# A decoder layer's last residual: inverse root read from PSUM, additions split between GpSimd and VectorE

### What does this kernel compute?

```python
def rmsnorm(x, g):
    y = x * rsqrt(mean(x * x, axis=-1) + 1e-6)
    return y * g

x = x + gt_a * rmsnorm(mix, g_post_mix)
h = rmsnorm(x, g_pre_mlp) * (1.0 + sc_m) + sh_m
y = square(relu(h @ w_up)) @ w_down        # 2048 -> 8192 -> 2048
x = x + gt_m * rmsnorm(y, g_post_mlp)      # float32, (2048 tokens, 2048 features) per core
```

### What was edited?

The inverse roots stay in banks 0 and 1 instead of going to `accw` in SBUF. The unit of the closing work is now one column half of a block, 128 x 512: c = 0 to 31. VectorE multiplies all 32, with the root read from its bank. For every third one (c = 2, 5, ..., 29, ten in all) ScalarE copies the residual into one of banks 2 to 7, and VectorE adds it from there; the other 22 additions go to GpSimd, from SBUF. Left out here are renamings of semaphores and the wait of the late residual loads for the new readers.

```diff
-    POOL_ADDS = (0, 3, 6, 9, 12)
+    IN_BANK = [c for c in range(32) if c % 3 == 2]
+
+    def x_bank(c):
+        return bank[(2, 3, 4, 5, 6, 7)[IN_BANK.index(c) % 6]]
+
+    def x_sbuf(c):
+        return xlast[c // 2 % 12][:, c % 2, :]
+
+    def x_added(c):
+        return at("last", c) if c in IN_BANK else at("fin", "last", c)
...
     def mlp_scalar(act, square):
         for s in (10, 11):
-            root(s, bank[s - 10][:, :], accw[:, s - 10, :])
+            root(s, bank[s - 10][:, :], bank[s - 10][:, :])
+        for c in IN_BANK:
+            i = IN_BANK.index(c)
+            act.wait_ge(*x_in(c // 2))
+            if i >= 6:
+                act.wait_ge(*at("last", IN_BANK[i - 6]))
+            elif i >= 2:
+                act.wait_ge(*at("c11", NU - 1))
+            act.activation(out=x_bank(c)[:, :], in_=x_sbuf(c), func=AF.Copy).then_inc(*up("x_bank", c))
...
     def mlp_vector(dve):
-        for m in range(KC):
-            if m == 0:
-                for s in (10, 11):
-                    dve.wait_ge(*at("root", s))
-                dve.wait_ge(*at("scaled", NU - 1, "11"))
-            dve.tensor_tensor(out=y_at(m), in0=y_at(m), in1=accw[:, :, :], op=ALU.mult).then_inc(*up("rmul", m))
-            if m not in POOL_ADDS:
-                dve.wait_ge(*x_in(m))
-                dve.wait_ge(*at("rmul", m))
-                dve.tensor_tensor(out=y_at(m), in0=y_at(m), in1=xlast[m % 12], op=ALU.add).then_inc(*up("last", m))
+        dve.wait_ge(*at("root", 11))
+        dve.wait_ge(*at("scaled", NU - 1, "11"))
+
+        def add_bank(c):
+            b = y_at(c // 2)[:, c % 2, :]
+            dve.wait_ge(*at("x_bank", c))
+            dve.wait_ge(*at("rmul", c))
+            dve.tensor_tensor(out=b, in0=b, in1=x_bank(c)[:, :], op=ALU.add).then_inc(*up("last", c))
+
+        for c in range(32):
+            b = y_at(c // 2)[:, c % 2, :]
+            dve.tensor_tensor(out=b, in0=b, in1=bank[c % 2][:, :], op=ALU.mult).then_inc(*up("rmul", c))
+            if c - 1 in IN_BANK:
+                add_bank(c - 1)
...
     def mlp_gpsimd(pool, add):
-        for m in POOL_ADDS:
-            pool.wait_ge(*x_in(m))
-            pool.wait_ge(*at("rmul", m))
-            pool.tensor_tensor(out=y_at(m), in0=y_at(m), in1=xlast[m % 12], op=ALU.add).then_inc(*up("last_pool", m))
+        for c in range(32):
+            if c not in IN_BANK:
+                b = y_at(c // 2)[:, c % 2, :]
+                pool.wait_ge(*x_in(c // 2))
+                pool.wait_ge(*at("rmul", c))
+                pool.tensor_tensor(out=b, in0=b, in1=x_sbuf(c), op=ALU.add).then_inc(*up("fin", "last", c))
...
     def mlp_sync(sp):
         for m in range(KC):
-            sp.wait_ge(*(at("last_pool", m) if m in POOL_ADDS else at("last", m)))
+            sp.wait_ge(*x_added(2 * m))
+            sp.wait_ge(*x_added(2 * m + 1))
             sp.dma_start(out=T["outP"][2][:, m, :], in_=y_at(m)[:, 0, :]).then_inc(*up16(f"stored{m // 4}", 1, m, 0))
             sp.dma_start(out=T["outP"][3][:, m, :], in_=y_at(m)[:, 1, :]).then_inc(*up16(f"stored{m // 4}", 1, m, 1))
```

More of the change, by code:

```diff
@@ L1851, in extra @@
             for i in norm_in(n - 1):
-                act.wait_ge(*at("y2late", i))
+                act.wait_ge(*at("pool_mul", "h2", i))
                 act.activation(out=h2t[:, i, :], in_=Y[1][:, i, :], func=AF.Identity, bias=col(modT, 48 + i),
@@ L2066, in norm @@
                     pool.wait_ge(*at(f"x1s{i // 4}", 3))
-                pool.tensor_tensor(out=Y[1][:, i, :], in0=Y[1][:, i, :], in1=accs[1][:, :], op=ALU.mult).then_inc(*up("y2late", i))
+                pool.tensor_tensor(out=Y[1][:, i, :], in0=Y[1][:, i, :], in1=accs[1][:, :], op=ALU.mult).then_inc(*up("pool_mul", "h2", i))
         def finish(n):
@@ L2074, in finish @@
                     pool.wait_ge(*at("scaled", 63, "11"))
-                pool.tensor_tensor(out=b, in0=b, in1=accs[c % 2][:, :], op=ALU.mult).then_inc(*up("fin_mul", c))
+                pool.tensor_tensor(out=b, in0=b, in1=accs[c % 2][:, :], op=ALU.mult).then_inc(*up("pool_mul", "y", c))
                 pool.wait_ge(*at(xs_sem(c), "x1", c))
-                pool.wait_ge(*at("fin_mul", c))
+                pool.wait_ge(*at("pool_mul", "y", c))
                 pool.tensor_tensor(out=b, in0=b, in1=xs_of(c)[:, :], op=ALU.add).then_inc(*up("fin", c))
@@ L2154, in last_load @@
             if m >= 12:
-                sp.wait_ge(*(at("last_pool", m - 12) if m - 12 in POOL_ADDS else at("last", m - 12)))
+                for c in (2 * m - 24, 2 * m - 23):
+                    sp.wait_ge(*(at("x_bank", c) if c in IN_BANK else at("fin", "last", c)))
             for hf in range(2):
```

### What did one profiled run look like?

The page is one execution under the profiler, slowest core; times in us unless marked ns, Lnnn a source line. Parts: engine busy times, 40 slices in busy tenths (PEclk is TensorE's granted clock), DMA queues, the critical chain, the costliest instruction groups (busy, mean ns, idle before and its releaser), DMA issues.

```text
span 2850.4 us, 46167 instructions; the slowest of 8 cores (2845.2 to 2850.4 us)
## 1 busy us (share of the span) xinstructions
PE 2652.4 (93%) x14000; PEld 1264.0 (44%) x14000; DVE 1946.7 (68%) x3085; ACT 1018.1 (36%) x1672; POOL 608.6 (21%) x690
## 2 busy tenths in 40 slices
PE   3899999999999999889999999999899999999992
PEld 1456444565444444334444444444334444444441
DVE  1434664445555466998778778779888777777797
ACT  2212443655555344443141140244420421412441
POOL 1010110000001255654100000015554000000043
PEclk9999999999999999999999999999999999999996
DMA  9985655434437333455666565566767555555564
GB/s 217 206 137 120 111 97 99 80 71 73 81 67 140 83 119 119 153 121 103 133 109 129 105 128 102 89 142 133 178 146 151 88 89 86 86 89 89 112 125 162
DMA packets 100239, 332.67 MB, mean 117 GB/s; under 512 B 11776, under 2 KB 17152, under 8 KB 93472
## 3 DMA queue, kind: packets, MB, share of 16 engines
q0 software_dynamic: 58320, 211.97, 44.9%
q1 hardware_dynamic: 41680, 117.75, 12.7%
HBM read 496.47 MB, written 45.15 MB: 190 GB/s over the span
## 4 chain that ended last, share of the span: by engine, by line
PE 78%; DVE 8%; issue 5%; DMA 4%; ACT 3%; POOL 2%; DVEq 0%; ACTq 0%; SPq 0%; POOLq 0%
PE bank L1754 49%; PE bank L760 10%; PE bank L952 4%; PE bank L773 4%; DMA rmod<-wMA 3%; PE bank L893 2%; PE bank L874 2%; PE bank L894 2%; POOL acc L1456 2%; PE bank L939 1%; DVE bank L1314 1%; PE bank L845 1%; DVE ws L1705 1%; PE bank L726 1%; DVE y L2049 1%
## 5 line engine op out<-in xcount | busy, mean ns | idle before, releaser
L1754 PE MATMUL bank<-mix,ws 128*128 128x512 bf16 x2560 | 566.2, 379 | 8.3 <-DVE uv L1960 8.2
L1705 DVE TENSOR_TENSOR ws<-raw 128x1024 bf16<-128x1024 bf16 x640 | 467.9, 771 | 11.1 <-DMA raw<-wD 11.0
L1754 PE MATMUL bank<-h,ws 128*128 128x512 bf16 x2048 | 456.5, 379 | 0.2 <-DVE ws L1705 0.2
L1754 PEld LDWEIGHTS bank<-mix,ws 128*128 128x128 bf16 x2560 | 249.9, 98 | 313.5 <-issue 14.7
L760 PE MATMUL bank<-hT,ring 128*128 128x512 bf16 x1472 | 367.9, 379 | 1.9 <-DVE sq L1232 1.2
L1754 PEld LDWEIGHTS bank<-h,ws 128*128 128x128 bf16 x2048 | 200.3, 98 | 242.0 <-issue 0.6
L1083 ACT ACTIVATE Pb<-bank,Ctok 128x512 bf16<-128x512 f32 (+1 forms) x320 | 193.5, 623 | 259.4 <-DVE bank L1314 251.4
L1456 POOL TENSOR_TENSOR acc<-acc,sq 128x512 f32<-128x512 f32 x180 | 243.3, 1352 | 195.1 <-ACT sq L1127 178.8
L1866 ACT ACTIVATE m<-bank 128x512 f32<-128x512 f32 x128 | 75.8, 592 | 543.7 <-PE bank L1754 543.7
L952 PE MATMUL bank<-mix,WO 128*128 128x512 bf16 x1024 | 233.1, 382 | 6.4 <-DVE Y L1352 3.9
L760 PEld LDWEIGHTS bank<-hT,ring 128*128 128x128 bf16 x1472 | 139.3, 98 | 152.1 <-issue 7.5
(11 more groups left out here) (213 smaller groups left out, 3663.1 us busy)
## 6 DMA issues: line engine op xcount, KB each, us to landing
raw<-wU POOLq DMA_DIRECT2D x128, 512.0 KB, 5.2
raw<-wD POOLq DMA_DIRECT2D x128, 512.0 KB, 5.3
ring<-wMB POOLq DMA_DIRECT2D x64, 512.0 KB, 6.3
ring<-wA POOLq DMA_DIRECT2D x34, 512.0 KB, 6.2
Y<-xP SPq DMA_DIRECT2D x16, 1024.0 KB, 6.7
x1s<-Y SPq DMA_DIRECT2D x16, 1024.0 KB, 3.9
outP<-y SPq DMA_DIRECT2D x64, 256.0 KB, 2.9
xstA<-xP SPq DMA_DIRECT2D x8, 1024.0 KB, 17.5
```

The lines of the kernel that those rows point to most:

```text
L1705: dve.tensor_tensor(out=ws[i][:, :], in0=w[:, a, :], in1=w[:, b, :], op=op).then_inc(*up("wsum", n, i))
L1754: ins = pe.matmul(bank_of(n, i)[:, :], lhsT=w[:, p * 128:p * 128 + 128], rhs=rhs, start=first and p == pairs[0], stop=end and p == pairs[- ...
```

### How fast was the old version?

| | before |
|---|---|
| time, median of 3 runs | 2854.23 us (2853.35 to 2949.82) |
| the profiled execution's own time | 2851.98 us |
| span of its slowest core | 2850.4 us |
| PE busy | 2652.4 us (93%) |
| DVE busy | 1946.7 us (68%) |
| ACT busy | 1018.1 us (36%) |
| POOL busy | 608.6 us (21%) |
| granted TensorE clock by core | 0.983 to 0.985 |

### What was expected?

Elementwise work behind the last matmul sets the end, GpSimd finishing last: 2804.81 + 0.9 + 30.2 = 2835.9 us against 2847.4 before. Saving 11.5 us gives 2842.7 us, range 2838.5 to 2849.5 us.

### Faster or slower?

The kernel needs nearly the same time, 0.42% less.

| | before | after |
|---|---|---|
| median of 17 runs each | 2863.38 us | 2843.66 us |
| ratio, after to before | | 0.9958, 95% interval 0.9942 to 0.9974 |
| one core (core 5): first instruction of the tail to the last addition | 42.6 us | 27.9 us |
| the same core: last addition to the end of the span | 3.0 us | 7.9 us |
| the two together | 45.6 us | 35.7 us |

What follows compares the result with a forecast made beforehand.

Steps and rivals of the forecast that it cites:

- its mechanism: Tail after the last matmul: with one operand in a bank, VectorE and GpSimd no longer hold each other; saving 11.5 us.
- The slower outcome that it priced at 2871 us: Tail: GpSimd still excludes VectorE despite bank operands; 29.0 + 30.2 = 59.2 us, 16.6 us longer; no chance of its own.
- The sum: Tail's last addition ends at 2835.9 us on GpSimd instead of 2847.4 us on VectorE, saving 11.5 us, 0.4%.
- 1.37 us each with the gaps between them: Tail: GpSimd's 22 additions of 512 columns at 1.37 us each, 30.2 us, starting about 0.9 us after VectorE.
- The last store follows as before: End of the kernel: the last store comes after the last addition as before the change, adding no time.
- The late loads: Tail: the four late residual loads are still asked for about 20 us ahead of their use.
- 0.69 us per addition: Tail: a VectorE instruction with a bank operand takes 0.69 us beside GpSimd; ScalarE's copies, about 0.61 us each, run ahead.
- VectorE's share: Tail: VectorE's 32 multiplications and 10 additions, 42 x 0.69 = 29.0 us, ending before GpSimd.

### Why was the prediction right in its mechanism and wrong in two terms of its sum?

**The main cause, shown.** The gain needs VectorE's multiplications to read the inverse root from PSUM, and ten of the additions to be off GpSimd. With two operands in SBUF, VectorE and GpSimd took turns: before the change, a VectorE addition beside a GpSimd addition took 3.17 us instead of 1.23. With one operand in a bank neither was held, at 0.60 us per multiplication and 1.23 us per GpSimd addition. With only the root put back into SBUF and all else as changed, the stretch from the first multiplication to the last addition went from 27.9 to 46.0 us, the tail as a whole from 35.7 to 49.1 us, and the kernel to 1.0013 of the time before the change. The finer units and the new split without the root in its bank are thus 3.5 us worse than the old tail (45.6 us), and the bank is worth 13.4 us on top of them. The bank alone does not make the gain either: with the roots in their banks and all 32 additions on GpSimd the tail was 43.0 us. The roots in banks with the old whole blocks and the old five additions on GpSimd were not run. The prediction had this mechanism. The slower outcome that it priced at 2871 us, the two engines still excluding each other in spite of the bank, did not come.

The Trainium skill states this contention in "SBUF — State Buffer", section "Who interferes with whom": a VectorE instruction with two SBUF inputs contends with a GpSimd instruction that reads SBUF, and one with at most one SBUF input, outside the modes that use both port pairs, does not. The runs agree with it both ways (1.24 us per multiplication in the repeat with the root in SBUF, 0.60 us with the root in a bank).

**The sum.** It said 11.5 us less, 0.4%; the measured ratio is 0.9958, 0.42%, with 0.26 to 0.58% as its interval. The forecast of 2842.7 us stands beside a median of 2843.66 us. The range of 2838.5 to 2849.5 us stood on one median of the kernel before, 2854.23 us from three runs, with no room for that base to move. In the 17 runs of the comparison the median of the kernel before was 2863.38 us, and the ratio applied to that gives 2851.4 us, above the range, although the changed kernel's own median lies inside it. That the saving came out is partly luck: two terms were wrong in opposite directions, one by 3.3 us too long and one by 4.9 us too short, so that the tail gave 9.9 us where the sum had 11.5.

- *"1.37 us each with the gaps between them"*, 30.2 us for GpSimd: mis-sized. In the stretch that it was read from, each addition adds to the result of the one before and the code makes it wait for that; in the tail the additions are independent, GpSimd had no wait between them, and 22 of them took 27.0 us, 1.23 each. The last addition came 27.9 us after the first multiplication, not 0.9 + 30.2 = 31.1, so the engines saved 14.8 us (42.63 less 27.85).
- *"The last store follows as before"*: put at no change, and this is the step that failed. The prediction did not set the bytes of the tail against its new length. The last store's issue followed the last addition at once, but the time from the last addition to the end grew from 3.0 to 7.9 us. The tail moves 10.5 MB, 32 stores and 8 late loads of 256 KB; spread over the old tail they left idle slices, in the new one the DMA engines are busy without a pause and a store lands 6.3 us after its issue instead of 2.5. The new tail asks for these bytes within 25.3 us; at 409 GB/s, the most that the DMA engines moved in any slice of about 1 us of the tail before or after, they take 25.7 us. With the eight late loads left out, 2.1 MB less, the same engine work ended at the same 27.9 us and the drain was 3.0 to 3.4 us. So 4.9 of the 14.8 us went into a backlog of transfers that the faster engines made: 9.9 us of the tail's 45.6 are left.

**The late loads.** The prediction had the four late residual loads, one block and two transfers each, asked for about 20 us ahead of their use. They were issued 14 to 16 us ahead of their GpSimd additions, which was enough: GpSimd had no wait between its additions, and only ScalarE's copies waited for these loads, well before VectorE needed them. But their issues, 0.85 to 1.57 us a block, stood between the stores in SyncE's queue. By GpSimd's pace the fifth block was ready at about 2814.5 us (an estimate, 2805.92 + 7 x 1.23) and its first store was issued at 2818.43. By the last block the issue had caught up, so what is left at the end is transfers; how much of them goes back to this order, and how much to the bytes alone, stays open.

**A part that does not reach the end.** The prediction counted on ScalarE's copies for its 0.69 us per addition. For the engines they count: with them removed and VectorE adding the residual from SBUF, the additions end 4.5 us later, at 32.3 us. But the tail then is 35.3 to 36.6 us against 35.4 to 36.5 with them, because the drain shrinks by as much. VectorE's ten additions could read SBUF for the same time of the kernel; what counts at the end is that ten of them are off GpSimd. With all 32 additions on GpSimd the tail was 43.0 us.

**VectorE's share** was put at 29.0 us (0.69 us each); it took 25.2 us, since successive instructions overlap and start every 0.60 us. It did not matter, as GpSimd ended last.

### What carries over to other kernels?

Where VectorE and GpSimd work side by side in SBUF, look for VectorE rows that are longer than the same shape alone: the time spent waiting for the other engine is inside the instruction and not in its idle time. Putting one operand that is reused into a free bank can end it, as it did here. When the last stretch gets shorter, ask next whether its transfers still fit: divide its bytes by the time between the first and the last issue. Here 270 GB/s asked for left a drain of 3.0 us, and so did 333 GB/s with the late loads left out (8.42 MB in 25.3 us, core 1); 352 GB/s with VectorE adding from SBUF (10.5 MB in 29.8 us, core 0) left 3.0 us on that core and up to 4.3 on the others; 415 GB/s left 7.9. After the change the 10.5 MB took 32.3 us from the first store's issue to the end of the span, 325 GB/s. Engine work that ended 4.5 us later did not move the end, so a further engine saving there should be worth little until fewer bytes move or they move earlier; that was not tried.

### What did the runs show of the hardware that was not expected?

- With the root in SBUF, VectorE was held at each multiplication that met a GpSimd addition, 3.71 us for three, but the bank additions between them stayed at 0.68 us beside the same GpSimd work: the hold went by the operands of each single instruction.
- With only VectorE's ten additions reading two SBUF operands, GpSimd paid about as much as VectorE: 1.43 us per addition instead of 1.23, some 4.5 us over its 22, beside 0.50 us more for nine of VectorE's ten and 0.80 for the first. Just 10 of VectorE's 42 instructions were of that kind.
- The backlog at the end is one of transfers: SyncE's issue of a store took 0.33 to 0.46 us for the last two blocks of the changed kernel, no more than before, and the issue of the last pair began 0.07 us after the last addition (2833.01 against 2832.94 us).
